# Low weight parts of the feed-forward layers on VectorE, the product gate times up on GpSimd

## The edit

The low parts of all slots of the three layers are VectorE's, where one in three was GpSimd's. The product gate times up, one pass over 128x256 in each step, goes from VectorE to GpSimd, with the same waits.

```diff
     if name[:3] == "ffn":
-        return j % 3 == 2 and 5 < j < 3 * NF - 1
+        return False
...
-                        dve.wait_ge(*at(("silu", tag, f)))
-                        if conv is not None:
-                            dve.wait_ge(*at(("fcv", tag, f, 1)))
-                        else:
-                            dve.wait_ge(*at(("fs", tag, f, 1)))
-                        if f >= 2:
-                            dve.wait_ge(*at(("act_lo", tag, f - 2)))
...
-                        v.tensor_tensor(FA[:, f % 2, :], src[0], src[1], ALU.mult).then_inc(
-                            *inc("ffn_act", ("fa", tag, f)))
...
+            def gated_product(tag, f, conv):
+
+                pool.wait_ge(*at(("silu", tag, f)))
+                pool.wait_ge(*at(("fcv", tag, f, 1) if conv else ("fs", tag, f, 1)))
+                if f >= 2:
+                    pool.wait_ge(*at(("act_lo", tag, f - 2)))
+                gate, up = (FC[:, 2 * (f % 2) + i, :] if conv else FS[:, 2 * (f % 3) + i, :] for i in range(2))
+                g.tensor_tensor(FA[:, f % 2, :], gate, up, ALU.mult).then_inc(*inc("ffn_act", ("fa", tag, f)))
+
             for n in SPLIT:
...
+                if SLOT_NAME[n][:3] == "ffn" and SLOT_PLACE[n] == 0:
+                    for f in range(NF):
+                        gated_product("f" + SLOT_NAME[n][3], f, SLOT_NAME[n] != "ffn0")
                 lo_part(n)
```

More of the change, by code:

```diff
@@ L2486, in ffn @@
                                     *inc("ffn_conv", ("fcv", tag, f, g)))
-                        dve.wait_ge(*at(("silu", tag, f)))
-                        if conv is not None:
-                            dve.wait_ge(*at(("fcv", tag, f, 1)))
-                        else:
-                            dve.wait_ge(*at(("fs", tag, f, 1)))
-                        if f >= 2:
-                            dve.wait_ge(*at(("act_lo", tag, f - 2)))
-                        src = (FS[:, 2 * (f % 3), :], FS[:, 2 * (f % 3) + 1, :]) if conv is None else \
-                            (FC[:, 2 * (f % 2), :], FC[:, 2 * (f % 2) + 1, :])
-                        v.tensor_tensor(FA[:, f % 2, :], src[0], src[1], ALU.mult).then_inc(
-                            *inc("ffn_act", ("fa", tag, f)))
                     if f == NF - 2:
```

## What the kernel has to compute

```python
def _swiglu(hn, w_gate, w_up, w_down):                  # ffn0
    return (jax.nn.silu(hn @ w_gate) * (hn @ w_up)) @ w_down

def conv_ffn(h, w_up, conv_w, conv_b, w_down):          # ffn1, ffn2
    u = h @ w_up
    up = jnp.pad(u, ((0, 0), (CONV_WIDTH_2 - 1, 0), (0, 0)))
    c = conv_b
    for i in range(CONV_WIDTH_2):
        c = c + up[:, i:i + S] * conv_w[i]
    gate, val = c[..., :D_FF_2], c[..., D_FF_2:]
    return (jax.nn.silu(gate) * val) @ w_down
```

## Baseline

| | before |
|---|---|
| time, median of 3 | 1186.84 us (1186.32 to 1187.58) |
| the profiled execution: its time, its span | 1187.9 us, 1186.1 us |
| busy: PE, DVE, ACT, POOL | 1163.1, 852.3, 658.6, 224.4 us |
| 1080 to 1120 us, of 40: PE, DVE, ACT, POOL | 40.00, 28.52, 22.03, 11.68 us |
| chain that ended last, from 1010.72 to 1161.22 us | PE alone, 150.50 us |
| the same chain, from 1161.23 to 1172.83 us | DVE and ACT in turn |

### Its profile

How to read it: one execution, slowest core, us unless ns; L and a number is a source line. 1 busy time by engine, 2 the same in 40 slices (tenths; PEclk the granted TensorE clock), 3 DMA queues, 4 the chain that set the end, 5 groups by cost and what they waited for, 6 DMA issues and landing times.

```text
span 1186.1 us, 21922 instructions
## 1 busy us (share of the span) xinstructions
PE 1163.1 (98%) x8678; PEld 1046.8 (88%) x8678; DVE 852.3 (72%) x1521; ACT 658.6 (56%) x1142; POOL 224.4 (19%) x142
## 2 busy tenths in 40 slices
PE   9999999999999999999998999999999999999997
PEld 8888889999888888798897899999799888999996
DVE  6997856745766766677787777777855677777776
ACT  4346556645544544565656555555655566555555
POOL 2020000201032322010001223231312201323230
PEclk9999999999999999999999999999999999999999
DMA  8433334535656565443344565655433443565651
GB/s 348 142 108 107 125 115 160 166 97 178 201 187 198 180 195 182 157 127 112 118 143 140 163 196 178 195 178 181 157 125 125 142 143 110 186 190 185 190 178 46
DMA packets 51653, 188.47 MB, mean 159 GB/s; under 512 B 5728, under 2 KB 5856, under 8 KB 51040
## 3 DMA queue, kind: packets, MB, share of 16 engines
q1 hardware_dynamic: 51552, 187.07, 48.5%
HBM read 186.00 MB, written 1.05 MB: 158 GB/s over the span
## 4 chain that ended last, share of the span: by engine, by line
PE 88%; DVE 7%; ACT 3%; issue 1%; POOL 0%; DVEq 0%; ACTq 0%
PE banks L487 57%; PE banks L517 7%; PE banks L966 7%; PE banks L968 4%; DVE w_lo L1877 2%; PE banks L1039 1%; DVE a_parts L1889 1%; PE banks L1053 1%; PE banks L1019 1%; PE banks L608 1%; DVE arena L2482 1%; PE banks L1156 1%; PE banks L809 1%; PE banks L912 1%; ACT arena L1714 1%
## 5 line engine op out<-in xcount | busy, mean ns | idle before, releaser
L487 PE MATMUL banks<-a_parts,w_hi 128*128 128x256 f32 x2288 | 422.3, 286 | 5.5 <-DVE w_lo L1877 3.6
L1268 ACT ACTIVATE w_hi<-w_raw 128x1024 fp32r<-128x1024 f32 x313 | 328.8, 1052 | 155.9 <-PE banks L487 98.6
L487 PEld LDWEIGHTS banks<-a_parts,w_hi 128*128 128x128 f32 x2288 | 359.7, 192 | 14.7 <-issue 6.8
L2759 POOL TENSOR_TENSOR w_lo<-w_raw,w_hi 128x1024 fp32r<-128x1024 f32 x77 | 187.1, 2430 | 728.3 <-ACT w_hi L1268 728.3
L487 PE MATMUL banks<-a_parts,w_lo 128*128 128x256 f32 x1144 | 323.9, 283 | 0.0
L1877 DVE TENSOR_TENSOR w_lo<-w_raw,w_hi 128x1024 fp32r<-128x1024 f32 x236 | 291.4, 1236 | 38.8 <-ACT w_hi L1268 37.6
L487 PEld LDWEIGHTS banks<-a_parts,w_lo 128*128 128x128 f32 x1144 | 219.6, 192 | 0.0
L487 PE MATMUL banks<-w_hi,b_parts 128*128 128x512 f32 x416 | 130.8, 396 | 2.0 <-DVE b_parts L2510 1.1
L966 PE MATMUL banks<-b_parts,w_hi 128*128 128x512 f32 x352 | 125.2, 398 | 0.0
L1714 ACT ACTIVATE arena<-arena,pars 128x256 f32<-128x256 f32 x88 | 53.0, 602 | 120.5 <-DVE arena L2475 120.5
L487 PE MATMUL banks<-b_parts,w_hi 128*128 128x256 f32 x576 | 106.9, 287 | 0.8 <-DVE b_parts L2341 0.7
(11 more groups left out here) (416 smaller groups left out, 1545.7 us busy)
## 6 DMA issues: line engine op xcount, KB each, us to landing
w_raw<-in_weights SPq DMA_DIRECT2D x342, 512.0 KB, 3.5
arena<-in_mem SPq DMA_DIRECT2D x2, 1024.0 KB, 9.5
h<-in_x SPq DMA_DIRECT2D x1, 1024.0 KB, 5.1
early<-in_mem SPq DMA_DIRECT2D x1, 1024.0 KB, 15.8
out_h<-h SPq DMA_DIRECT2D x4, 256.0 KB, 2.7
cons<-in_cons SPq DMA_DIRECT2D x1, 546.0 KB, 7.7
arena<-in_late SPq DMA_DIRECT2D x1, 448.0 KB, 4.1
pars<-in_pars SPq DMA_DIRECT2D x1, 290.5 KB, 3.0
```

The source lines that it names most:

```text
L487: ins = mm(out, l, r, start=start and n == 0, stop=stop and n == 2, skip_group_check=check)
L1268: do(WHI[:, ring(n), :], RAW[:, n % RAW_SLOTS, :], ACT.Copy).then_inc(*inc("w_hi_made", ("w_hi", n)))
L2759: g.tensor_tensor(WLO[:, ring(n), :], RAW[:, n % RAW_SLOTS, :], WHI[:, ring(n), :].bitcast(F32), ALU.subtract).then_inc(*inc("w_lo_pool", ...
```

## On the chip

Run time went up by 0.99%.

The changed kernel took 1199.30 us (median of four runs, 1197.67 to 1199.98) where the kernel before took 1186.73 us (also four runs). By these medians it is slower by 12.6 us; the ratio on record is 1.0099, with a 95% interval of 1.0087 to 1.0111.

A forecast was written before the change was run, and what follows sets the result against it. TensorE was taken to bound the feed-forward layers before the change. Slips of 12 to 14 us in two convolution layers, less 1 to 2 us at layer ends, gave 1198 us, between 1190 and 1206 in 8 of 10 cases.

The forecast's parts named there:

- The loop closes in 8.85 us instead of 8.50: In the two convolution layers, one three-slot step was to take about 8.85 us instead of TensorE's 8.50.
- the chain through four engines: Dependent work of one step in the two convolution layers, predicted not to fit into TensorE's 8.50 us.
- The additional low part costs 0.4 us in the first half of the loop: VectorE's added low part before scaling the second product: 3.3 us from the first scaling, where it was 2.88.
- From the product over GpSimd, ScalarE's high half and the down weights' high part to their low part, 5.6 us: Loop's second half: taps 2.09, product 0.75, high half 0.42, high part 1.04, low part 1.15, hand-overs 0.15; 5.6 us.
- A slip of 0.3 to 0.35 us in each of some 20 steps: Delay per step in the convolution layers, coming out at the layer's end: 6 to 7 us a layer, 12 to 14 in two.
- The ends of the layers give back 1 to 2 us: At the layers' ends the products leave VectorE's chain, claimed to gain 1 to 2 us.
- The other side, a loop that stays at 8.50 us and 1184 us: Chain overlaps better, loop keeps 8.50 us, products at the ends are gained: 1184 us; faster by over 0.2% had 0.11.

## Looking back

### Why the prediction was right, and where its reasons were not

Forecast were 1198 us between 1190 and 1206, and slower; 1199.3 were measured. The main cause of the outcome is the product gate times up on GpSimd. With the low parts moved and the product left on VectorE the kernel took 1185.62 us, no different from before; with the product moved too it took 1199.30. In the two convolution layers one step of the loop of VectorE and ScalarE takes 8.37 us with the product on VectorE and 8.72 us with it on GpSimd, and so is longer than TensorE's 8.50.

The product does this in two ways at once. From the end of VectorE's last tap to the end of the product it takes 0.88 us on GpSimd, where it took 0.53 on VectorE; ScalarE's high half of the product, its high part of the down weights and VectorE's low part of these follow only then. These 0.35 us are as much as the loop grew. Beside that, VectorE's low part of the up weights stands still while GpSimd multiplies and takes 1.70 us instead of 1.22. The second way is enough by itself: when ScalarE made the high part of the down weights ahead of the high half, so that it no longer waited for the product, the loop was still 8.62 us and the kernel took 1193.62 us; 18 steps in the middle of the third layer then lost 2.80 us, where the changed kernel lost 4.64. That the first would be enough by itself is read from the timelines, where the low part of the down weights starts 0.03 us after ScalarE's high part; no run shows it alone.

- **The loop closes in 8.85 us instead of 8.50** (its terms, 3.3 and 5.6 us, add up to 8.9): it measured 8.72, in halves of 3.18 and 5.53. That the chain through four engines leaves TensorE's pace, in the two layers with a convolution and not in the first, was right: the second layer lost 5.90 us and the third 5.91, the first nothing.
- **The additional low part costs 0.4 us in the first half of the loop** (3.3 us where it was 2.88): as a cost of the change, this step failed. The 2.88 us were a wait for TensorE, and the first half is indeed 3.18 us with the low part in it; but with the low parts moved alone the loop ran in 8.37 us, as before (8.38). On GpSimd the same low part ran across a tap of VectorE, which then took 1.67 us instead of 0.48; that came back. The trace of the kernel before showed it already, with taps of 0.80 us in the third layer beside others of 0.48, and the forecast did not ask why.
- **From the product over GpSimd, ScalarE's high half and the down weights' high part to their low part, 5.6 us**: right, at 5.53 us. What the forecast left out is that VectorE stands still while GpSimd multiplies, which would have held the loop at 8.62 us without that way. VectorE gained only 0.18 us by giving its product away, since it then waits 0.25 us for ScalarE, and its low part of up then starts 0.12 us behind GpSimd's product. How much the standing still can cost, a further run showed: a product on GpSimd that nobody waits for, added to the kernel with the low parts moved alone, brought the loop to 8.80 us and the kernel to 1203.18.
- **A slip of 0.3 to 0.35 us in each of some 20 steps**: 0.26 us in each of 18 on average (156.92 against 152.28 us), 4.6 us in the third layer.
- **The ends of the layers give back 1 to 2 us**: wrong in sign. In the third layer the first two steps cost 0.70 us and the last ones with the end 0.57. In the first step the product itself is on the chain, 0.74 us on GpSimd where VectorE took 0.43; in the others it is the low part that stands still, 1.70 us instead of 1.22. This error and the slip's size cancelled, so that the sum is closer than its terms; that closeness is luck.
- **The other side, a loop that stays at 8.50 us and 1184 us**: that is what the low parts alone do (1185.62 us). One of the two parts of the change would have been harmless, though no gain.

The Trainium skill, "SBUF — State Buffer", section "Who interferes with whom", says that a VectorE instruction with two SBUF inputs contends with a GpSimd instruction that reads SBUF, and its section "SBUF: two separate sides" that whichever starts first keeps the ports for its whole instruction while the other fully blocks. The traces agree: VectorE's low part that starts second ends 1.08 us after GpSimd's product, at 1.70 us instead of 1.22, and a product that starts second takes 1.60 us instead of 0.74.

### What to carry to other kernels

Work that is taken off VectorE for GpSimd can be paid for twice, as here: by the longer way from engine to engine, and by the next VectorE operation that reads two tiles from SBUF and stands still meanwhile. Look for operations on VectorE that take longer than their own shape elsewhere, and see what GpSimd was doing then. Two ways of nearly the same length can hold a loop together, and taking one away then gives back only the difference: 0.10 us a step here. Price the two halves of such a swap one by one, against the loop's own free time (visible where TensorE has a backlog) and not against the bounding engine's pace: here 0.12 us of room a step looked like 0.79 us of waiting. And a busy share says little, as the kernel with the busier VectorE was the quicker one (898.3 us busy and 1185.62 us, against 895.3 and 1199.30).

### What the runs showed of the hardware

- The blocking goes by who starts first, in both directions. The same product on GpSimd took 0.74 us where it started ahead of VectorE's low part and 1.60 us where it started behind it. VectorE's tap of 0.48 us took 0.80, 0.92 or 1.67 us where it started behind a GpSimd operation, and each time ended 0.28 or 0.29 us after that one.
- The operations that were seen to grow have both operands in SBUF. A scaling that reads PSUM and one SBUF tile did not: at 1084.75 in the kernel before, 0.79 us into GpSimd's 2.40 us low part, it took its 0.42 us as elsewhere.
- GpSimd's product needs 1.8 times VectorE's time at 256 columns (0.74 against 0.42 us) and its low part twice as much at 1024 (2.40 against 1.22 us). The Trainium skill, "GPSIMD Engine Reference", section 3.1 "Elementwise — side-by-side cycle accounting", gives 1.96 times for an addition of 2048 columns. The 1024 columns of this case agree, at 1.97; the 256 columns are below it.
